# mLSTM recurrence of a hybrid block: context units moved between projection chunks, scores kept, banks freed one by one

## What was changed

Four things are changed in the recurrence. (1) The four context units and the scores of the first image unit are issued between the chunks of the last projection tile; for that they use other banks (keys in bank 4, sums in banks 0 to 3), values, weighted keys and state lie elsewhere in memory, and the gate columns are turned one tile earlier. (2) The column sums are made in one group of 24 small matmuls ahead of the last turn, from totals of which four are copied aside. (3) The raw scores of each first visit are copied by ScalarE (`keep_scores`) from banks 0 and 1 into memory, and the second visit multiplies them from there and makes no scores of its own. (4) The numerators' banks are freed one by one: three signals of `hs_ready` for each unit instead of one. The turn of unit u - 2 moves from between the two halves of the numerators of unit u to behind the key-value sums of unit u. In ScalarE's stream `keep_scores(u + 1)` stands ahead of `decay(u + 1)`. The diff, cut to its core:

```diff
@@ -619,8 +625,26 @@
                 second.append(u)
             seen.add(n)
         sec_index = {u: i for i, u in enumerate(second)}
+        first_of = {units[u][1]: x_index[u] for u in x_units if u not in second}
+        by_bank = ((0, 2, 4), (1, 3, 5), (6, 7))
         carried = len(units) - 2
-        v_slot = [u if u < 2 else 3 - u if u < 4 else u % 2 for u in range(len(units))]
+
+        def keys_bank(u):
+
+            return 4 if u <= 4 else 5
+
+        def sums_bank(u):
+
+            return 2 * (u % 2) if u < 4 else 6
+
+        v_slot = [u if u < 2 else 3 - u if u < 4 else (2, 3, 0)[(u - 4) % 3] for u in range(len(units))]
+
+        def values_landed(u):
+
+            if u < 4:
+                return sem(f"v_in{v_slot[u]}"), 16
+            loads = (u - 4) // 3 + 1
+            return sem(f"v_in{v_slot[u]}"), {0: 16, 2: 16, 3: VALUES_BASE}[v_slot[u]] + 16 * loads
         assert units[2][1] == units[1][1] and units[3][1] == units[0][1]
...
@@ -988,26 +1010,33 @@
                         sp.wait_ge(sem("gated"), i - 1)
                     sp.dma_start(och[:, i % 2, :], o_scr[units[u][1] - 2]).then_inc(sem(f"o_in{i % 2}"), 16)
 
-            for i in range(4):
-                rows_in(x_units[i])
-            sp.wait_ge(sem("unit_done"), 4)
+            sp.wait_ge(sem("vo_done"), written)
+            rows_in(x_units[0])
+            for i in range(2):
+                sp.wait_ge(sem(f"stage_out{i}"), 16 * ((written + 1 - i) // 2))
+            sp.wait_ge(sem("v_in1"), 16)
             values_in(4)
+            rows_in(x_units[1])
+            sp.wait_ge(sem("vo_done"), len(evacs))
             values_in(5)
+            rows_in(x_units[2])
+            rows_in(x_units[3])
             for i in range(2):
                 sp.wait_ge(sem(f"stage_out{i}"), run[i])
+            sp.wait_ge(sem("state_zero"), SUMS_KEPT)
             for u in range(4, len(units)):
                 if u == 14:
-                    sp.wait_ge(sem("modcol1_ready"), M + 2)
                     sp.dma_start(mo_raw[:], a["mlstm_w"][len(MSEQ) + 2][:, 0:2048]).then_inc(sem("mo_in"), 16)
                 if u in (15, 16):
                     tile_out(K_MOUT + u - 15, a["mlstm_w"][len(MSEQ) + u - 15], (K_MOUT + u - 15) % 2)
-                if u >= 6:
-                    sp.wait_ge(sem("unit_done"), max(4, u - 1))
-                    values_in(u)
                 if u + 2 >= x_units[4] and u + 2 in x_index:
                     rows_in(u + 2)
+                if 6 <= u + 1 < len(units):
+                    sp.wait_ge(sem("unit_done"), u - 1)
+                    values_in(u + 1)
                 gates_in(u - 1)
             gates_in(len(units) - 1)
...
+            def k_tile(n, pair):
+                return k_x[:, pair, (n - 2) * CH:(n - 1) * CH] if n >= 2 else k_c[:, pair, n * CH:(n + 1) * CH]
+
+            def keys_turned(u):
+
+                dr, n = units[u]
+                if u >= 1:
+                    pe.wait_ge(sem("kw_ready"), u)
+                for pair in range(4):
+                    mm = pe.transpose(ps[:, keys_bank(u), P * pair:P * pair + P], k_tile(n, pair), ident[:])
+                mm.then_inc(sem("kt_done"), 1)
+
+            def key_values(u):
+
+                dr, n = units[u]
+                pe.wait_ge(sem("kw_ready"), u + 1)
+                for h in range(HEADS):
+                    pair, par = h // 2, h % 2
+                    out = ps[64 * par:64 * par + 64, sums_bank(u) + pair // 3, (P + 1) * (pair % 3):(P + 1) * (pair % 3 + 1)]
+                    mm = pe.matmul(out, kw[u % 2][:, 64 * h:64 * h + 64], vch[v_slot[u]][:, h, :], start=True, stop=True)
+                mm.then_inc(sem("unit_done"), 1)
+
+            def front(u):
+
+                dr, n = units[u]
+                if u < carried:
+                    keys_turned(u)
+                if u in sec_index:
+                    return
+                i = x_index[u]
+                if i == 0:
+                    pe.wait_ge(sem("state_ready"), 4 * 3)
+                else:
+                    pe.wait_ge(sem("sd_ready"), i)
+                    pe.wait_ge(sem("scores_kept"), KEPT_BASE + i)
+                for pair in range(4):
+                    for par in range(2):
+                        r = slice(64 * par, 64 * par + 64)
+                        t = slice((n - 2) * CH, (n - 1) * CH)
+                        mm = pe.matmul(ps[:, par, P * pair:P * pair + P], k_x[r, pair, t], q_x[r, pair, t],
+                                       start=True, stop=True)
+                mm.then_inc(sem("s_done"), 1)
+
+            def columns_behind(i):
+
+                if i == 3:
+                    gate_columns()
+
+            def units_behind(i):
+
+                if i == 0:
+                    pe.wait_ge(sem("cols_ready"), 4)
+                    pe.wait_ge(sem("k_scaled"), 8)
+                    pe.wait_ge(sem("kctap_done"), 8)
+                    keys_turned(0)
+                if 1 <= i <= 4:
+                    u = i - 1
+                    pe.wait_ge(*values_landed(u))
+                    if u >= 2:
+                        pe.wait_ge(sem("state_ready"), 4 * (u - 1))
+                    key_values(u)
+                    if u < 3:
+                        keys_turned(u + 1)
+                if i == 6:
+                    front(4)
+
             first_chunks(0, 4)
             ctx_out(FT - 1)
             first_chunks(4, KT)
@@ -1719,84 +1813,48 @@
                 if kind == "qk":
                     qk_tile(t, {0: "c_ffn", 1: "c_pre1"}.get(i))
...
                     pe.wait_ge(sem("sd_ready"), i + 1)
                     pe.wait_ge(sem("qa_ready"), i + 1)
-                    if i >= 1:
-                        pe.wait_ge(sem("hs_ready"), i)
-                    pe.wait_ge(sem("state_ready"), 4 * (u - 1))
+                    pe.wait_ge(sem("state_ready"), 16 if i == 0 else 4 * (u - 1))
+                    if i == 0:
+                        pe.wait_ge(sem("kw_ready"), u + 1)
 
                     def num_of(h):
                         b, j = (2 + 2 * (h % 2), h // 2) if h < 6 else (3, h - 6)
                         return ps[:, b, (P + 1) * j:(P + 1) * (j + 1)]
 
-                    for h in range(HEADS):
-                        pair, par = h // 2, h % 2
-                        pe.matmul(num_of(h), dmat[:, i % 4, h, :], vch[:, v_slot[u], h, :],
-                                  start=(h in (0, 1, 6)), stop=False, skip_group_check=True)
-                    if u >= 2:
-                        turn(u - 2)
+                    for g, heads in enumerate(by_bank):
+                        if i >= 1:
+                            pe.wait_ge(sem("hs_ready"), 3 * (i - 1) + g + 1)
+                        for h in heads:
+                            pe.matmul(num_of(h), dmat[:, i % 4, h, :], vch[v_slot[u]][:, h, :],
+                                      start=(h in (0, 1, 6)), stop=False, skip_group_check=True)
                     for h in range(HEADS):
                         pair, r = h // 2, slice(64 * (h % 2), 64 * (h % 2) + 64)
                         if h == 7:
                             pe.wait_ge(sem("sixth_head"), i + 1)
-                        mm = pe.matmul(num_of(h), qa[r, i % 4, pair, :], state[r, dr, pair, :],
+                        mm = pe.matmul(num_of(h), qa[i % 4][r, pair, :], state[r, dr, pair, :],
                                        start=False, stop=True, skip_group_check=True)
                         if h == 6:
                             mm.then_inc(sem("sixth_head"), 1)
                     mm.then_inc(sem("num_done"), 1)
                 if u >= carried:
+                    turn(u - 2)
                     return
-                pe.wait_ge(sem("kw_ready"), u + 1)
-                if u >= 1:
-                    pe.wait_ge(sem("state_ready"), 4 * u)
-                for h in range(HEADS):
-                    pair, par = h // 2, h % 2
-                    out = ps[64 * par:64 * par + 64, 6 + pair // 3, (P + 1) * (pair % 3):(P + 1) * (pair % 3 + 1)]
-                    mm = pe.matmul(out, kw[:, u % 2, 64 * h:64 * h + 64], vch[:, v_slot[u], h, :], start=True, stop=True)
-                mm.then_inc(sem("unit_done"), 1)
+                pe.wait_ge(sem("state_ready"), 4 * u)
+                key_values(u)
+                turn(u - 2)
 
...
             def turn(u):
 
@@ -1804,35 +1862,38 @@
                     return
                 i = sec_index[u]
                 pe.wait_ge(sem("gated"), i + 1)
-                pe.wait_ge(sem("sd_ready"), sum(1 for v in x_units if v <= u + 3))
                 if i >= 1:
                     pe.wait_ge(sem("glo_ready"), i)
+                else:
+                    pe.wait_ge(sem("sd_ready"), len(first_of))
+                    pe.wait_ge(sem("scores_kept"), KEPT_BASE + len(first_of))
                 for h in range(HEADS):
```

(185 more changed lines are left out.)

35 lines of the change are left out of this document (13 added, 22 removed), and 2 rows, old and new, of the table shared.

## What the kernel has to compute

```python
def _mlstm_mixer(h, ...):
...
    q, k, v, o, ig_f, ig_b, lf_f, lf_b = _mlstm_inputs(h, w_in, b_gate, conv_w, conv_b, grid)
    h_f, st_f = _mlstm_chunkwise(q, k, v, ig_f, lf_f, state_f0, with_output)
    flip = lambda a: jnp.flip(a, axis=2)
    h_b, st_b = _mlstm_chunkwise(flip(q), flip(k), flip(v), flip(ig_b), flip(lf_b), state_b0, with_output)
    hs = h_f + flip(h_b)
    return (jax.nn.sigmoid(o) * hs) @ w_out, st_f, st_b
...
# inside _mlstm_chunkwise, per chunk of tokens:
    c_chunk = jnp.einsum('bhcsk,bhcsv,bhcs->bhckv', k, v, w_end)     # the chunk's key-value sum
    n_chunk = jnp.einsum('bhcsk,bhcs->bhck', k, w_end)
...
    C_new = a[..., None, None] * C + e[..., None, None] * cc         # the carried state
...
    s = jnp.einsum('bhctk,bhcsk->bhcts', q, k) * d_w                 # scores x decay
    num = jnp.einsum('bhcts,bhcsv->bhctv', s, v) + a_t[..., None] * jnp.einsum('bhctk,bhckv->bhctv', q, c_prev)
    den = jnp.sum(s, axis=-1) + a_t * jnp.einsum('bhctk,bhck->bhct', q, n_prev)
    h = num / jnp.maximum(jnp.abs(den), jnp.exp(-m_t))[..., None]
```

## Where the time went without the edit

| What | Value |
|---|---|
| measured time, median of 3 | 2297.99 us (2297.55 to 2300.24) |
| profiled execution | 2295.55 us, span 2293.7 us |
| TensorE busy over the span | 2206.8 us (96%) |
| VectorE, ScalarE, GpSimd busy | 1517.5, 1008.7, 1023.8 us |
| last matmul of the projection tiles starts (chain) | 1361.73 us |
| numerators start, first visits, units 4 and 5 | 1381.10, 1387.49 us |
| numerators start, second visits, units 12, 13, 14, 15 | 1431.76, 1438.59, 1445.47, 1453.88 us |
| numerators start, units 16, 17, 18, 19 | 1463.79, 1472.09, 1480.40, 1490.35 us |
| last division of the recurrence ends (chain) | 1500.06 us |
| TensorE in first visits, by the chain: key turn, scores, numerators, key-value sums | 0.59, 1.09, 1.98 + 1.10 + 0.49, 1.03 us |

### Profiler output for the unedited kernel

How to read it: one execution, slowest core, us unless ns; L and a number is a source line. 1 busy time by engine, 2 the same in 40 slices (tenths; PEclk the granted TensorE clock), 3 DMA queues, 4 the chain that set the end, 5 groups by cost and what they waited for, 6 DMA issues and landing times.

```text
span 2293.7 us, 35558 instructions
## 1 busy us (share of the span) xinstructions
PE 2206.8 (96%) x13230; PEld 1836.1 (80%) x13230; DVE 1517.5 (66%) x1994; ACT 1008.7 (44%) x1633; POOL 1023.8 (45%) x612
## 2 busy tenths in 40 slices
PE   7989999999999999999999999789999999999997
PEld 5657788888888889998899998667778888888885
DVE  5477566677797835465654727744677777888886
ACT  4654344444444455553532324333554444444443
POOL 0037667777500046662211115530498777771002
PEclk9999999999999999999999999989999999999998
DMA  8764432222382466534332346712212222228352
GB/s 342 253 226 165 162 131 85 82 83 82 110 317 67 165 243 226 177 129 162 116 113 80 104 140 191 251 56 74 74 50 83 81 82 82 110 99 292 129 175 101
DMA packets 123635, 326.32 MB, mean 142 GB/s; under 512 B 11376, under 2 KB 40816, under 8 KB 111216
## 3 DMA queue, kind: packets, MB, share of 16 engines
q1 hardware_dynamic: 105936, 299.35, 37.8%
q10 hardware_dynamic: 17568, 25.17, 3.0%
HBM read 269.82 MB, written 54.66 MB: 141 GB/s over the span
## 4 chain that ended last, share of the span: by engine, by line
PE 88%; DVE 3%; ACT 3%; DMA 2%; POOL 2%; issue 2%; ACTq 0%; SPq 0%; DVEq 0%; POOLq 0%
PE ps L1449 11%; PE ps L1451 11%; PE ps L1450 11%; PE ps L1079 6%; PE ps L1578 6%; PE ps L1081 6%; PE ps L1080 6%; PE ps L1579 6%; PE ps L1580 6%; PE ps L1622 3%; PE ps L1624 3%; PE ps L1623 3%; PE ps L1777 2%; PE ps L1217 1%; PE ps L1353 1%
## 5 line engine op out<-in xcount | busy, mean ns | idle before, releaser
L3120 DVE SCALAR_TENSOR_TENSOR acc<-ps,fcv,acc 128x945 f32<-128x945 f32 (+2 forms) x320 | 391.1, 1222 | 83.0 <-ACT acc L2299 49.6
L3865 POOL TENSOR_TENSOR w_lo<-raw,w_hi 128x2048 fp32r<-128x2048 f32 x36 | 170.2, 4728 | 374.8 <-ACT w_hi L2080 260.3
L3924 POOL TENSOR_TENSOR p_s_lo<-p_s_val,p_s_hi 128x512 fp32r<-128x512 f32 x160 | 242.8, 1527 | 116.1 <-ACT p_s_hi L2243 115.8
L1578 PE MATMUL ps<-da_hi,dw_hi 128*128 128x512 f32 x560 | 218.9, 391 | 0.0
L1579 PE MATMUL ps<-da_hi,dw_lo 128*128 128x512 f32 x560 | 218.1, 389 | 0.0
L1580 PE MATMUL ps<-da_lo,dw_hi 128*128 128x512 f32 x560 | 217.9, 389 | 0.0
L1622 PE MATMUL ps<-w_hi,hx_hi 128*128 128x256 f32 x512 | 145.4, 284 | 3.0 <-ACT stage L2652 3.0
L1623 PE MATMUL ps<-w_lo,hx_hi 128*128 128x256 f32 x512 | 144.9, 283 | 0.0
L1624 PE MATMUL ps<-w_hi,hx_lo 128*128 128x256 f32 x512 | 144.9, 283 | 0.0
L1578 PEld LDWEIGHTS ps<-da_hi,dw_hi 128*128 128x128 f32 x560 | 105.1, 188 | 23.4 <-issue 1.6
L1580 PEld LDWEIGHTS ps<-da_lo,dw_hi 128*128 128x128 f32 x560 | 105.1, 188 | 22.2
(11 more groups left out here) (515 smaller groups left out, 6502.0 us busy)
## 6 DMA issues: line engine op xcount, KB each, us to landing
f_raw<-in_ffn_w SPq DMA_DIRECT2D x25, 1024.0 KB, 5.0
modw<-in_modw SPq DMA_DIRECT2D x48, 512.0 KB, 8.4
raw<-in_ffn_w SPq DMA_DIRECT2D x23, 1024.0 KB, 5.0
a_scr<-fprod SPq DMA_DIRECT2D x40, 512.0 KB, 2.6
land_w<-in_ffn_w SPq DMA_DIRECT2D x40, 512.0 KB, 4.1
f_raw_b<-in_ffn_w SPq DMA_DIRECT2D x18, 1024.0 KB, 5.0
land_b<-a_scr SPq DMA_DIRECT2D x30, 512.0 KB, 5.0
raw<-in_mlstm_w SPq DMA_DIRECT2D x14, 1024.0 KB, 5.2
```

Of the source, the lines that this page charges most:

```text
L1578: pe.matmul(out, dw_hi[r][:, ws], da_hi[r][:], start=begins, stop=False, skip_group_check=True)
L3120: dve.scalar_tensor_tensor(out, src, cv[:, t:t + 1], out, ALU.mult, ALU.add).then_inc(sem("tap_done"), 1)
L3924: pool.tensor_tensor(p_lo[p][:], src, p_hi[p][:].bitcast(F32), ALU.subtract).then_inc(S.sem("lo_in"), 1)
```

## Measured

Slower: a run takes 1.3% more time than it did.

The changed kernel takes 2328.01 us (median of 4, 2326.44 to 2329.08) against 2298.32 us for the kernel before beside it: a ratio of 1.0132, with a 95% interval of 1.012 to 1.0144. It is slower by 29.7 us.

| Stretch | before, us | after, us | difference |
|---|---|---|---|
| numerators of unit 4 start at | 1381.10 | 1374.68 | -6.4 |
| unit 4 to unit 12 (first visits) | 50.59 | 68.70 | +18.1 |
| unit 12 to unit 14 | 13.78 | 13.22 | -0.6 |
| unit 14 to unit 18 | 34.93 | 47.75 | +12.8 |
| unit 18 to unit 19 | 9.95 | 11.34 | +1.4 |

The account below looks back on a forecast made before the run. TensorE was taken to end nearly all waits around the change. The terms -9 - 1.5 - 3 + 14 + 6 + 1 + 3 = +10.5 us gave 2308 us, in a range of 2296 to 2320 us.

Parts of the forecast that it names:

- First visits: First visits: the next unit's decay waits for its scores and their copy; loop about 8.7 us instead of 6.3, +14 us.
- Second visits 14 to 17: Units 14 to 17: turn behind key-value sums that wait for carry; about 10.4 us a unit against 8.7, +6 us.
- The last two units and the end: Last two second visits, without key-value sums, gain 3 us; at the end column sums may delay the last turn, +1 us.
- The clock as a lump: TensorE's granted clock, 0.83 in 1480 to 1490 us, may fall earlier with more gaps: +3 us.
- The head: Last projection matmul to first numerators: column sums, a 4.06 us wait and start-up go, a 2.5 us wait comes; 9 us saved.
- Units 12 and 13: First two second visits: lose their 1.09 us of scores and overlap numerators with divisions, 1.5 us saved together.
- The other side: Scores wait hidden, carry not holding key-value sums: first visits 6.3 us, second 8.3, about 2286 us; chance of faster 0.12.

## Afterwards

### Why the prediction had the direction right and the size wrong

The forecast was 2308 us, 10.5 us slower, in a range of 2296 to 2320; measured were 2328.01 us, 29.7 us slower. It named the two orders that made the kernel slower. Its terms for the first visits and for units 14 to 17 were too small, and its term for the end had the wrong sign.

**The main cause: two orders of instructions within an engine's stream.** The changed kernel has the copy of the scores ahead of the exponents in ScalarE's stream, and the turn of a finished chunk behind the key-value sums in TensorE's. With the exponents ahead of the copy again, the kernel took 2312.98 us; with the turn back between the two halves of the numerators, 2306.24 us; with both, 2291.41 us, which is 0.9973 of the kernel before (0.9961 to 0.9984). The two cost 36.5 us together, and everything else in the change is a gain of about 6 us.

**First visits: right in mechanism, short in size.** The forecast was that the exponents of the next unit, which ran ahead before, would now wait for its scores and their copy, and that the loop would close at 8.7 us instead of 6.3 for six units, +14 us. The chain shows that loop: scores, copy 1.03, exponents 2.34, product, carry 1.13, key-value sums 1.10, key turn 0.59, scores 1.11, 8.3 to 8.6 us at full rate. Units 4 to 12 became 18.1 us longer, though. The other 4 us are mostly the granted clock: from 1390 to 1440 us it was 0.83 to 0.95, in the longest units the key turn and the scores ran at the 1.2 GHz level (1.04 and 2.03 us instead of 0.59 and 1.11), and units took up to 10.1 us. With needless transposes in the idle time, every wait left as it was, the clock stayed at 0.99 to 1.00 there and units took 8.53 us; units 4 to 12 were 3.2 us shorter, and 14.9 us longer than before, close to the 14 us. The remainder includes a load of ScalarE's table, 1.28 us, ahead of the exponents of unit 5, which the forecast did not have.

**Second visits 14 to 17: +6 us forecast, +12.8 measured.** The forecast was 10.4 us a unit against a mean of 8.7 (for four units that makes 6.8 us rather than 6), since the turn would wait behind key-value sums that wait for the carry, while g_lo stood ahead of the divisions. That the place of the turn is what lengthens these units is shown: with the turn alone put back they took 33.0 us in all instead of 47.8, against 34.9 before. The steps that failed are the durations in the loop, and in three units its path. The product was taken as 1.21 us from a row in which one input lay in PSUM; with both inputs in SBUF it took up to 3.00 us when it began beside an operation of GpSimd. It is on the chain from the numerators of unit 15 to those of unit 16, which took 13.6 us; there the key-value sums and the turn also took 1.99 and 1.91 us instead of 1.10 and 1.04, in a stretch of 10 us with a granted clock of 0.62. In the other three units (10.7, 12.2 and 11.3 us) the key-value sums followed the numerators and not the carry, and the first half of the numerators took 2.79, 3.78 and 3.58 us where 1.98 is the time at full rate. In the middle one of these both paths were nearly as long: the carry behind a product of 3.00 us ended 0.4 us before the numerators.

With the scores made again in PSUM, and so without slow products, the four units took 41.0 us, 10.0 to 10.6 us each, near the forecast. But in that kernel TensorE had more work, and the clock was 1.00 from 1450 to 1480 us. How the excess of some 7 us divides between the products and the clock stays open.

In the timeline GpSimd's multiplication began at 1450.01 and took 2.35 us, the product began at 1450.44 and ended at 1453.44, 1.1 us behind it, and the mask that GpSimd began at 1452.32 took 3.33 us instead of 2.35. Where the product began first, by 0.17 us at 1494.14, it took 1.22 us and GpSimd's multiplication 3.27. By the Trainium skill, page SBUF — State Buffer, section "Who interferes with whom", a VectorE instruction with two SBUF inputs contends with a GpSimd instruction that reads SBUF, and the order of issue decides which of them waits; the trace agrees, with 3.00 against 1.22 us for the product that began second.

**The last two units and the end: -2 us forecast, +8.2 measured, the largest miss.** Two units without key-value sums were to gain 3 us, since the numerators' banks come free one by one, and the column sums were to cost 1 us. The step that failed: the moved turn was priced in units 14 to 17 only, and put at nothing in the last two. There it stands behind both halves of the numerators, and g_hi, g_lo and the divisions of the next unit behind it. With the turn alone put back, unit 18 to 19 took 8.53 us instead of 11.34 (9.95 before), and from unit 19 to the output projection it was 20.21 us instead of 23.53 (16.69 before). That is 6.1 of the 8.2 us. So the gain forecast for the banks was not absent: with the turn put back unit 18 to 19 is 1.4 us shorter than before, and the moved turn hid that. The 24 column sums took 9.0 us in one group on the chain, at a granted clock down to 0.50, against 5.6 us for the three groups before. With 22 of them left out the output projection started 4.3 us sooner behind unit 19 in the trace, though the times, 2324.83 against 2328.01 us, do not settle it. The sums were priced at their old rate and taken to fit into a wait.

**The clock as a lump: +3 us.** The forecast put it beside the other terms as a small extra. It lengthened them one by one: it showed in the first visits, the key-value sums and turns, the numerators and the column sums. How many of the 29.7 us it is in all stays open; filling the idle time with needless transposes gave 8 us by the medians, of which 3.2 can be located, in the first visits.

**The head: -9 us forecast, -6.4 measured.** The context units moved and the wait of 4.06 us for values went, as said. The last projection tile ended some 2 us later than the work moved into it adds up to. The start of unit 4 also differs by up to 3 us between kernels that are alike up to it (1374.4 to 1377.4 us), so this difference isn't traced further.

**Units 12 and 13: -1.5 us forecast, -0.6 measured.** The scores were gone there, but a product of 3.00 us on the chain gave most of it back.

**The other side.** The strongest way to a faster kernel was said to be a time of 2286 us, if neither order held anything up. With both orders put back it is 2291.41 us. There the first visits are at 6.33 us as that case said. One first visit took 11.2 us, behind a load of queries that landed late, and in the second visits the chain led to chunks of the output gate that took 8.0 and 13.2 us to land. What each of these cost was not measured.

### What to carry to other kernels

A new instruction that waits for a late result, put ahead of one that used to run ahead in the same engine's stream, takes away that lead; here swapping the two was worth 15 us, even with a new wait between copy and product. Follow a moved instruction to the next wait of every engine that depends on it, in each engine's program order, in every unit that has it, the last ones too, and close the loop in us. Price an operation from a row with its operands in the same memories and its neighbours at the same work, and where a loop opens gaps in TensorE, reckon its matmuls at the lower clock as well.

### What the runs showed of the hardware

- VectorE's product of two 128x1024 float32 operands took 1.22 us with one of them in PSUM, in all 16 cases of one kernel, beside GpSimd or not, and 1.22 to 3.38 us with both in SBUF. It was slow where a GpSimd operation had begun before it; where the product began first, GpSimd's operation took 3.27 us instead of 2.35.
- Work whose result nothing reads made a kernel faster: 2319.57 against 2328.01 us, with the granted clock at 0.99 to 1.00 from 1380 to 1440 us, where it was 0.83 to 0.95 from 1390 to 1440 us without it. The 16 matmul records of a group of scores took 1.11 us at the higher level and 2.03 us at the lower one.
- The exponents of unit 4, put among the evictions of the last projection tile, brought two table loads of 1.28 us for the exponents in place of one, and two in place of one for the evictions.
